# A two-layer decoder step on eight cores: the output projection of the state-space layer cut into 512x512 blocks, three of them multiplied inside the group loop, low halves issued ahead of waits, and one block multiplied whole in fp32

## The chip, the cores and the metric

One Trainium2 chip, all 8 cores. Each core runs the same program without talking to the others: the even cores take one 128-token chunk each of a 512-token prompt (with the chunks before it, for the state), the odd cores take two single-token samples each. The time is the device time in microseconds (us) of the slowest core; three runs of the kernel before gave 550.34, 550.39 and 552.77 us, median 550.39.

Engine names: PE is TensorE (PEld its weight load), DVE is VectorE, ACT is ScalarE, POOL is GpSimd, SP is the engine that issues the weight transfers.

## The reference

Everything is float32. The stages that matter here:

```python
# layer 0: state-space mixer (mamba2), 8 groups of 256 columns, inner width 2048
proj = h @ w_in                       # z, x, B, C, dt
conv, silu, scan ...                  # y for each group
y = y * silu(z)
yg = yg * rsqrt(mean(yg*yg) + eps)    # per group of 256
out = (yg.reshape(b, l, 2048) * norm_g) @ w_out      # the output projection, 2048 x 1024
x = x + out
# MLP 0: h2 = rmsnorm(x); x = x + relu(h2 @ w_up)**2 @ w_down     (1024 -> 4096 -> 1024)
# layer 1: chunk MLP mixer (gelu, gating), then MLP 1, then the final rmsnorm
```

Also returned: the new state of every group, the last convolution rows, and the v rows of layer 1.

## The kernel before, in words

**Weights.** All large weights come as 120 blocks of 128x2048 floats (1 MB), in one order: blocks 0 to 23 are the input projection (three per group: B and C, x, z), 24 to 31 the output projection, 32 to 63 MLP 0, 64 to 87 layer 1, 88 to 119 MLP 1. SP issues one transfer per block, strictly in that order, into raw buffers: a ring of 7, and four extra ones (`EXTRA`) in space that the group loop gives back at its end. Each transfer waits until the block that held its buffer before has been split (`raw_slot`).

**Split.** A float32 product is made of three products of a rounded type: ACT copies the block to its high half (`prepare` of ACT, line 921), DVE subtracts to get the low half (`prepare` of DVE, line 1182, or `make_low` of POOL for three blocks, line 443), and PE multiplies high x high, high x low and low x high (`three`, line 531). The halves live in three buffers, from the output projection on in four (`split_buffer`; the fourth lies in the tile `h`). A block's twelve 512-column products are its PE work.

**Group loop.** Iteration g multiplies five units of group g (B, C, x, x, z) into three PSUM banks in turn, and between them PE does the scan of group g-1 in four pieces (`scan_1` to `scan_4`). ACT and DVE do the convolution (`tap0`, `taps`), the scan's vector work (`scan_exps`, `scan_inputs`, `scan_decays`, `add_earlier`, `gate_y`, `states`) and the norm of y (`y_squares`, `y_root`, `norm_y`, `y_high`, `y_low`), and split three blocks.

**Tail of the loop.** After iteration 7 PE multiplies the output projection, block by block: `w_out(0)` to `w_out(5)` with the four scan pieces of group 7 between them, then the last two by `accumulate_last`, half a row of the result after the other. Block 24+j holds rows 256j to 256j+255 of `w_out` and all 1024 columns, so it needs y of group j alone, and fills two PSUM banks (`ACC`). Then `add_products` adds to x, `to_features` transposes x, and MLP 0 begins. Every engine runs its own list in order; semaphores (`yz_done`, `ylo_done`, `st_add`, ...) tie them.

Of the kernel before, what the change touches and what calls it, by code (L numbers as in the profile page):

```python
# [20 lines left out]
P = 128  # L21
# [33 lines left out]
EXTRA = ((31,), (34, 43), (37, 46), (38, 47))  # L55
W_IN = BUFS * GROUPS
W_OUT = DI // (2 * P)
# [26 lines left out]

def split_buffer(b):

    n = b - W_IN  # L90
    if n < BUFS:
        return b % BUFS, b - BUFS if b >= BUFS else None
    return n % (BUFS + 1), b - BUFS - 1 if n > BUFS else None
# [26 lines left out]
def program(nc):  # L120
# [25 lines left out]
    with ctx:  # L146
# [72 lines left out]
        tokmask = carve(1, NC)  # L219
        cnext = carve(32, 2, TAPS - 1)  # L220
        dt_e = carve(NC, HEADS)
        a_parts = carve(2, HEADS)
# [85 lines left out]
        unit_done, tap0_done, tap_done, silu_done = sem("unit_done"), sem("tap0_done"), sem("tap_done"), sem("silu_done")  # L308
        z_done, rows_kept = sem("z_done"), sem("rows_kept")
# [29 lines left out]

        def bank_free(engine, u):  # L340
            if u < 3:
                engine.wait_ge(h_lo_done, KT if u else 1)
                return
            g, i = divmod(u - 3, 5)
            if i == 4:
                engine.wait_ge(z_done, g + 1)
                if g:

                    engine.wait_ge(yroot_done, g)
            elif i == 1:  # L350
                engine.wait_ge(c_summed, g + 1)
            else:
                engine.wait_ge(tap_done, 3 * (4 * g + i + 1))

        def used(engine, b):
# [3 lines left out]
            if b < W_IN:  # L359
                engine.wait_ge(unit_done, 5 * (b // 3) + (2, 4, 5)[b % 3])  # L360
            else:
                engine.wait_ge(w_used, b - W_IN + 1)
# [15 lines left out]
        def low_made(engine, b):  # L378
# [3 lines left out]
            else:  # L382
                engine.wait_ge(lo_done, b + 1 - sum(q < b for q in POOL_LOWS))

        def unit_bank(g, i):
            return (5 * g + i) % 3
# [4 lines left out]
        def conv_tile(g, i):  # L391

            return (16 + g, 24 + g, 2 * g, 2 * g + 1)[i]

# [9 lines left out]
        def _(sp):  # L404
# [35 lines left out]
        def _(pool):  # L440
            def make_low(b):
                pool.wait_ge(hi_done, b + 1)
# [48 lines left out]
            pool.dma_start(conv_out, conv_rows[:, :, :]).then_inc(conv_stored, 16)  # L491
            pool.wait_ge(st_add, GROUPS)
# [34 lines left out]
        def _(pe):  # L527
# [185 lines left out]
            def accumulate_last(b, left, tile, norm):  # L713

                for half in range(2):
                    for j in range(2):
                        block_ready(b + j)
                        if norm == 0 and j == 1:
                            pe.wait_ge(ylo_done, GROUPS)
# [11 lines left out]
            def to_features(n, half):  # L731

                pe.wait_ge(x_added, 2 * n + half + 1)
                if n == 0:
                    pe.wait_ge(st_add, GROUPS)
                    pe.wait_ge(yz_done, GROUPS)
                else:
                    pe.wait_ge(a_lo_done, (0, FC, FC + W_CM)[n])
                for k in range(4):
                    c0 = (4 * half + k) * P  # L740
                    mm = pe.transpose(x_tile(4 * half + k), x[:, c0:c0 + P], ident[:, :])
                mm.then_inc(hT_tr, 1)

            def w_out(j):
                pe.wait_ge(ylo_done, j + 1)
                accumulate(B_OUT + j, (yT_hi, yT_lo), 2 * j, j == 0)

            for g in range(GROUPS):
                for i in range(5):
# [15 lines left out]
                    elif i > 1 and i < 4:  # L765
                        (scan_2, scan_3)[i - 2](g - 1)

            pe.wait_ge(tap_done, 3 * (4 * GROUPS - 1))
            pe.wait_ge(z_done, GROUPS)
            w_out(0)  # L770
            scan_1(GROUPS - 1)
            scan_4(GROUPS - 2)
            w_out(1)
            scan_2(GROUPS - 1)
            w_out(2)
            scan_3(GROUPS - 1)
# [130 lines left out]
        def _(act_e):  # L907
            split = [0]

            def prepare(end):  # L910

                for b in range(split[0], min(end + 1, BLOCKS)):
                    landed(act_e, b)
# [3 lines left out]
                    elif b >= W_IN:  # L917
# [101 lines left out]
            def y_high(g):  # L1019
                act_e.wait_ge(yn_done, 2 * g + 2)  # L1020
                nc.scalar.activation(yT_hi[:, 2 * g:2 * g + 2, :], y_work[:, :, :], ACT.Copy).then_inc(yhi_done, 1)

            for g in range(GROUPS):
# [19 lines left out]
                prepare(3 * g + 4)  # L1043
# [3 lines left out]
                prepare(3 * g + 5)  # L1047
# [3 lines left out]
            prepare(B_OUT + 3)  # L1051
            scan_exps(GROUPS - 1)
            prepare(B_OUT + 4)
            y_root(GROUPS - 2)
            prepare(B_OUT + 5)
            y_high(GROUPS - 2)
            prepare(B_OUT + 6)
            y_squares(GROUPS - 1)
            prepare(B_OUT + 7)
# [3 lines left out]
            def norm(n, third):  # L1063
# [3 lines left out]
                for k in range(KT):  # L1067
# [104 lines left out]
        def _(dve):  # L1172
            split = [0]

            def prepare(end):

                for b in range(split[0], min(end + 1, BLOCKS)):
                    if b in POOL_LOWS:
                        continue
                    dve.wait_ge(hi_done, b + 1)  # L1180
# [161 lines left out]
            def norm_y(g):  # L1342
# [286 lines left out]
```

## Time and profile before

The profile is one execution on its slowest core, core 4: that execution took 551.29 us, the span of core 4 was 549.6 us, the cores' spans ran from 542.7 to 549.6.

| | busy us | share of the span |
|---|---|---|
| PE | 521.6 | 95% |
| PEld | 434.1 | 79% |
| DVE | 449.0 | 82% |
| ACT | 397.7 | 72% |
| POOL | 56.5 | 10% |

Weights are read at 247 GB/s over the span as a whole. The chain that ended last is 56% PE, 17% DMA, 12% ACT and 10% DVE. A busy share is an average over stages; the stretches below show what each stage waits for. "Idle before" in brackets is the time in which the engine stood still just ahead of the instruction, with the instruction that ended it.

### The profile page before, as it was taken

The numbers are of one execution on the slowest core, as the hardware profiler recorded it, in microseconds if no ns is written. First come the engines' busy times: TensorE is split into PE (matmuls) and PEld (weight loads), VectorE is DVE, ScalarE is ACT, GpSimd is POOL, SyncE is SP. The second block draws the span as 40 slices with busy tenths as digits, with TensorE's granted clock in tenths as the row PEclk, the third lists the DMA queues.
The fourth block names the chain that finished last, engine by engine and source line by source line (L and its number), as shares of the span: only waits on it lengthen the run. The fifth ranks groups of instructions, "written<-read, shape, count | busy, mean of one in ns | idle before, by whom it ended". The sixth has DMA issues, their size and how long they took to land.

```text
span 549.6 us, 7204 instructions; the slowest of 8 cores (542.7 to 549.6 us)
## 1 busy us (share of the span) xinstructions
PE 521.6 (95%) x2700; PEld 434.1 (79%) x2700; DVE 449.0 (82%) x554; ACT 397.7 (72%) x453; POOL 56.5 (10%) x64
## 2 busy tenths in 40 slices
PE   3999899999999999998899999999999999989995
PEld 3789788888888888886678888887778777777774
DVE  2777899898989898988779888869798868877774
ACT  5667567575757676678398887879986799777772
POOL 1201201010101011110210050030000030000000
PEclk9999999999999999999999999999999999999998
DMA  8895334344344434649969999999999999999951
GB/s 201 318 343 199 147 116 154 119 150 125 143 126 144 138 131 141 204 170 308 333 205 320 354 335 334 346 342 339 345 333 326 348 350 341 341 337 336 339 179 38
DMA packets 21555, 136.00 MB, mean 247 GB/s; under 512 B 3040, under 2 KB 3824, under 8 KB 6160
## 3 DMA queue, kind: packets, MB, share of 16 engines
q1 hardware_dynamic: 19584, 129.53, 70.0%
q0 software_dynamic: 1936, 6.00, 3.4%
q8 instruction: 22, 0.36, 0.3%
q14 instruction: 13, 0.11, 0.1%
HBM read 132.69 MB, written 2.79 MB: 247 GB/s over the span
## 4 chain that ended last, share of the span: by engine, by line
PE 56%; DMA 17%; ACT 12%; DVE 10%; issue 3%; SPq 0%; ACTq 0%; DVEq 0%
PE ps L531 43%; DMA w_raw<-w_blocks 15%; ACT w_hi L921 6%; DVE w_lo L1182 5%; ACT h L921 2%; PE ps L665 2%; PE ps L628 2%; DMA x<-x_in 2%; DVE h L1182 2%; PE ps L656 1%; PE ps L684 1%; PE ps L687 1%; DVE h L1439 1%; PE ps L559 1%; PE ps L803 1%
## 5 line engine op out<-in xcount | busy, mean ns | idle before, releaser
L1182 DVE TENSOR_TENSOR w_lo<-w_raw,w_hi 128x2048 fp32r<-128x2048 f32 (+1 forms) x89 | 202.0, 2280 | 29.2 <-ACT w_hi L921 28.7
L531 PE MATMUL ps<-w_hi,h 128*128 128x512 f32 (+1 forms) x656 | 197.1, 374 | 5.8 <-DVE h L1439 5.5
L921 ACT ACTIVATE w_hi<-w_raw 128x2048 fp32r<-128x2048 f32 (+1 forms) x92 | 174.6, 1902 | 28.2 <-DMA w_raw<-w_blocks 25.5
L531 PEld LDWEIGHTS ps<-w_hi,h 128*128 128x128 f32 x656 | 119.6, 188 | 31.9 <-DVE h L1439 9.5
L531 PE MATMUL ps<-w_lo,h 128*128 128x512 f32 (+1 forms) x328 | 121.1, 369 | 0.0
L531 PE MATMUL ps<-h,w_hi 128*128 128x512 f32 x368 | 115.5, 395 | 0.0
L531 PEld LDWEIGHTS ps<-h,w_hi 128*128 128x128 f32 x368 | 68.0, 188 | 13.4
L531 PE MATMUL ps<-h,w_lo 128*128 128x512 f32 x184 | 71.7, 390 | 0.0
L531 PEld LDWEIGHTS ps<-w_lo,h 128*128 128x128 f32 x328 | 61.9, 189 | 9.6
L531 PE MATMUL ps<-h 128*128 128x512 f32 x264 | 66.6, 399 | 0.9 <-DVE h L1182 0.8
L1182 DVE TENSOR_TENSOR h<-w_raw,h 128x2048 fp32r<-128x2048 f32 x21 | 48.1, 2290 | 14.0 <-ACT h L921 14.0
L531 PEld LDWEIGHTS ps<-h 128*128 128x128 f32 x264 | 48.1, 188 | 11.3 <-DVE h L1182 1.7
L1262 DVE SCALAR_TENSOR_TENSOR arena<-ps,feat_sb,arena 128x511 f32<-128x511 f32 (+2 forms) x72 | 53.7, 745 | 1.7
L921 ACT ACTIVATE h<-w_raw 128x2048 fp32r<-128x2048 f32 x21 | 40.0, 1907 | 4.4 <-DMA w_raw<-w_blocks 4.4
L531 PEld LDWEIGHTS ps<-h,w_lo 128*128 128x128 f32 x184 | 34.5, 188 | 7.4
L980 ACT ACTIVATE arena<-ps,feat_sb 128x512 f32<-128x512 f32 x24 | 18.6, 776 | 24.3 <-PE ps L531 19.8
L443 POOL TENSOR_TENSOR w_lo<-w_raw,w_hi 128x2048 fp32r<-128x2048 f32 x3 | 14.5, 4836 | 80.7 <-ACT w_hi L921 80.7
L1042 ACT ACTIVATE arena<-ps 128x256 f32<-128x256 f32 x8 | 3.1, 384 | 26.4 <-PE ps L531 26.4
L1439 DVE TENSOR_TENSOR h<-ps,h 128x512 fp32r<-128x512 f32 x20 | 13.7, 684 | 5.3 <-ACT h L1085 5.3
L1085 ACT ACTIVATE h<-ps 128x512 fp32r<-128x512 f32 x20 | 11.9, 595 | 8.4 <-PE ps L803 8.2
L482 POOL DMA_DIRECT2D arena<-hstate x8 | 4.6, 576 | 125.4 <-DVE arena L1318 125.4
L993 ACT ACTIVATE arena<-arena 128x512 f32<-128x512 f32 (+1 forms) x32 | 16.6, 541 | 0.1
(208 smaller groups left out, 659.0 us busy)
## 6 DMA issues: line engine op xcount, KB each, us to landing
w_raw<-w_blocks SPq DMA_DIRECT2D x112, 1024.0 KB, 15.3
arena<-w_blocks SPq DMA_DIRECT2D x7, 1024.0 KB, 9.6
arena<-hstate POOLq DMA_DIRECT2D x8, 256.0 KB, 3.1
st_out<-arena POOLq DMA_DIRECT2D x8, 256.0 KB, 3.0
arena<-x_in SPq DMA_DIRECT2D x3, 512.0 KB, 7.0
w_raw<-w_blocks SPq DMA_DIRECT2D x2, 512.0 KB, 12.0
arena<-vg POOLq DMA_DIRECT2D x1, 1024.0 KB, 18.6
x<-x_in SPq DMA_DIRECT2D x1, 512.0 KB, 9.2
```

The lines of the kernel that those rows point to most:

```text
L443: nc.gpsimd.tensor_tensor(low(b), raw(b), high(b).bitcast(F32), ALU.subtract).then_inc(pool_lo_done, 1)
L531: mm = pe.matmul(out, left[a], right[b], start=first and n == 0, stop=last and n == 2)
L559: mm = pe.matmul(ps[:, B_DECAY, :], w_dt2[:, k, :], h[:, part, k, :], start=k == 0 and part == 0, stop=k == KT - 1 and part == 1)
L628: pe.matmul(ps[:, bank, 0:2 * (TS - t0)].rearrange("p (a t) -> p a t", a=2), w[0][:, k, P:2 * P], h[:, :, k, t0:TS], start=k == 0, stop=False)
L665: pe.matmul(ps[:, B_BTR, GD:2 * GD], b_tok[:, c, :], xdt[:, c, :], start=c == 0, stop=c == NC - 2)
L921: nc.scalar.activation(high(b)[:, cols], raw(b)[:, cols], ACT.Copy).then_inc(hi_done, 1)
L980: nc.scalar.activation(act_tile(g, i), src, ACT.Identity, bias=feat[:, c0 + 4:c0 + 5], scale=feat[:, c0 + 3:c0 + 4]).then_inc(tap0_done, 1)
L993: nc.scalar.activation(act_tile(g, i), act_tile(g, i), ACT.Silu).then_inc(silu_done, 1)
L1085: nc.scalar.activation(aT(h_hi, j), ps[:, TR + j % 2, :].rearrange("p (k t) -> p k t", t=CH), ACT.Copy)\
L1182: nc.vector.tensor_tensor(low(b)[:, cols], raw(b)[:, cols], high(b)[:, cols].bitcast(F32), ALU.subtract).then_inc(lo_done, 1)
L1262: nc.vector.scalar_tensor_tensor(out=dst, in0=src, scalar=feat[:, c0 + tap:c0 + tap + 1], in1=dst, op0=ALU.mult, op1=ALU.add).then_inc(tap ...
L1439: nc.vector.tensor_tensor(aT(h_lo, j), ps[:, TR + j % 2, :].rearrange("p (k t) -> p k t", t=CH), aT(h_hi, j).bitcast(F32), ALU.subtract).t ...
```

## The change

The same products are summed, in another cut and order.

- **Blocks of 512x512.** A block of the output projection is now 512 rows by 512 columns, `("o", p, half)`: pair p of groups (2p and 2p+1), half of the columns. It fills one bank.
- **Three blocks in the loop.** (0,0), (0,1) and (1,0) are multiplied in iterations 4, 5 and 6, behind the third unit and `scan_2`, in a bank of the unit ring; `add_out` of DVE adds them to x at once. A block is split in addition in each of these iterations. The unit ring and the split buffers follow the new lists `UNITS` and `PROJ_RELEASES`.
- **Tail.** The order on PE is (1,1), `scan_4(6)`, `scan_1(7)`, (2,0), `scan_2(7)`, the first half of (3,0), `scan_3(7)`, the first half of (3,1), `scan_4(7)`, (2,1), and the rest of (3,0) and (3,1) with the first transposes of x between.
- **One block whole.** Block (3,0), number 29, is neither split by ACT nor by DVE: PE multiplies the raw block by y in plain fp32, four products of 512 columns.
- **Low halves ahead of waits.** DVE makes the low halves of the blocks up to (3,1) ahead of `scan_inputs(7)`; POOL makes that of block 33 ahead of its wait for `st_add`.
- **Moved behind.** `states(7)` on DVE goes behind `add_products(0)`; the waits for `st_add` go from `to_features` to `rows_to_features` and to ACT's sum of squares of x. ACT's `y_root(6)` goes ahead of `scan_exps(7)`, which costs another table of functions ahead of `y_root(7)`.
- **Extra raw buffers.** They now serve blocks 29; 36 and 45; 39 and 48; 40 and 49 (before: 31; 34 and 43; 37 and 46; 38 and 47).

```diff
-EXTRA = ((31,), (34, 43), (37, 46), (38, 47))
+EXTRA = ((29,), (36, 45), (39, 48), (40, 49))
+O_AT = {4: (0, 0), 5: (0, 1), 6: (1, 0)}
+def projection_order():
+    for g in range(GROUPS):
+        order += [("bc", g), ("x", g)] + ([("o", *O_AT[g])] if g in O_AT else []) + [("z", g)]
+    return order + [("o", 1, 1), ("o", 2, 0), ("o", 3, 0), ("o", 3, 1), ("o", 2, 1)]
...
 # POOL
             pool.dma_start(conv_out, conv_rows[:, :, :]).then_inc(conv_stored, 16)
+            make_low(B_MLP0 + 1)
             pool.wait_ge(st_add, GROUPS)
...
 # PE
             def to_features(n, half):
                 if n == 0:
-                    pe.wait_ge(st_add, GROUPS)
                     pe.wait_ge(yz_done, GROUPS)
+                    pe.wait_ge(cdec_done, GROUPS)
+                    pe.wait_ge(dec_done, GROUPS)
+            def out_products(p, half, bank, k0, k1, start, stop):
+                b = o_block(p, half)
+                if b == WHOLE:
+                    landed(pe, b)
+                    q = raw(b).rearrange("p (k n) -> p k n", k=4)
+                    for k in range(k0, k1):
+                        pe.wait_ge(yn_done, 2 * g + 2)
+                        mm = pe.matmul(ps[:, bank, :], normed(g)[:, k % 2, :], q[:, k, :], ...)
+                ...
+                block_ready(b)
+                for k in range(k0, k1):
+                    pe.wait_ge(ylo_done, 2 * p + k // 2 + 1)
+                    mm = three(ps[:, bank, :], ...)
...
 # ACT, iteration g
-                prepare(3 * g + 3)
-                tap0(g, 3)
-                silu(g, 2)
+                prepare_next()
+                if g in O_AT:
+                    silu(g, 2)
+                    prepare_next()
+                    tap0(g, 3)
...
 # ACT, norm of x
                 act_e.wait_ge(x_added, 2 * n + 2)
+                if n == 0:
+                    act_e.wait_ge(st_add, GROUPS)
                 nc.scalar.activation(junk[:, 0, :], x[:, :], ACT.Square, accum_out=ss[:, 4 + n:5 + n]).then_inc(ss_done, 1)
...
 # DVE, iteration g
-                prepare(3 * g + 3)
+                prepare_next()
+                if g in O_AT:
+                    add_out(g)
+                    prepare_next()
                 taps(g, 3)
```

**DVE, from the gating of group 7 to the first low half of MLP 0.** Line 1334 and 1340 are `gate_y(7)`, 1182 a low half, 1344 to 1353 the norm and low part of y, 1318 and 1324 `states(7)`, 1421 the sum into x, 1408 the low features. Before:

```order
L1334 SCALAR_TENSOR_TENSOR arena<-arena,feat_sb,ps 128x128 x2
L1340 TENSOR_TENSOR arena<-arena,ps 128x256
L1182 TENSOR_TENSOR w_lo<-w_raw,w_hi 128x2048 x3
L1344 RECIPROCAL arena<-arena 128x128
L1348 SCALAR_TENSOR_TENSOR arena<-arena,feat_sb 128x128 x2
L1353 TENSOR_TENSOR yT_lo<-arena,yT_hi 128x256
L1182 TENSOR_TENSOR h<-arena,h 128x2048
L1318 TENSOR_TENSOR arena<-arena 128x512
L1324 TENSOR_TENSOR arena<-arena,ps 128x512
L1182 TENSOR_TENSOR w_lo<-w_raw,w_hi 128x2048
L1421 TENSOR_TENSOR x<-x,ps 128x512
```

The same stretch after the change (1431 and 1437 gate, 1279 low half, 1441 to 1450 norm, 1536 sum into x, 1520 low features, 1415 and 1421 `states(7)`):

```order
L1431 SCALAR_TENSOR_TENSOR arena<-arena,feat_sb,ps 128x128 x2
L1437 TENSOR_TENSOR arena<-arena,ps 128x256
L1441 RECIPROCAL arena<-arena 128x128
L1445 SCALAR_TENSOR_TENSOR arena<-arena,feat_sb 128x128 x2
L1450 TENSOR_TENSOR yT_lo<-arena,yT_hi 128x256
L1279 TENSOR_TENSOR w_lo<-w_raw,w_hi 128x2048
L1536 TENSOR_TENSOR x<-x,ps 128x512
L1520 SCALAR_TENSOR_TENSOR h<-ps,feat_sb,h 128x128 x4
L1536 TENSOR_TENSOR x<-x,ps 128x512
L1520 SCALAR_TENSOR_TENSOR h<-ps,feat_sb,h 128x128 x4
L1415 TENSOR_TENSOR arena<-arena 128x512
L1421 TENSOR_TENSOR arena<-arena,ps 128x512
```

Three low halves behind the gating are gone from here, one of two ahead of the sum into x is gone, and `states(7)` stands behind the features of x.

**ACT, from the exponentials of group 7 to the high half of block 32.** Line 1005 and 1008 are the exponentials, 1016 `y_root`, 1021 `y_high`, 1012 `y_squares(7)`, 921 a high half. Before:

```order
L1005 ACT_TABLE_LOAD
L1005 ACTIVATE arena<-ps 128x512
L1008 ACTIVATE arena<-arena 128x512
L921 ACTIVATE w_hi<-w_raw 128x2048
L1016 ACT_TABLE_LOAD
L1016 ACTIVATE arena<-ps,eps 128x128
L921 ACTIVATE w_hi<-w_raw 128x2048
L1021 ACTIVATE yT_hi<-arena 128x256
L921 ACTIVATE w_hi<-w_raw 128x2048
L1012 ACTIVATE arena<-arena 128x256
L921 ACTIVATE h<-arena 128x2048
L1016 ACTIVATE arena<-ps,eps 128x128
```

The same stretch after the change (1088, 1091 exponentials, 1106 `y_high`, 1004 high half, 1095 `y_squares(7)`, 1154 the square root that loads the table, 1099 `y_root(7)`):

```order
L1088 ACT_TABLE_LOAD
L1088 ACTIVATE arena<-ps 128x512
L1091 ACTIVATE arena<-arena 128x512
L1106 ACTIVATE yT_hi<-arena 128x256
L1004 ACTIVATE h<-w_raw 128x2048
L1004 ACTIVATE w_hi<-w_raw 128x2048
L1095 ACTIVATE arena<-arena 128x256
L1154 ACT_TABLE_LOAD
L1154 ACTIVATE root<-eps 128x1
L1099 ACTIVATE arena<-ps,eps 128x128
```

Two high halves instead of four stand here, and the table of square roots is loaded behind `y_squares(7)`, not ahead of it.

## Rows read from the trace of the kernel before

**Rows 1.** The page: DMA busy, in tenths, 40 slices of the span.

```profile
DMA  8895334344344434649969999999999999999951
```

**Rows 2.** Windows: us, PE, PEld, DVE, ACT, POOL busy, clock, DMA share, GB/s.

```profile
199.64:226.81 27.17, 27.17 (x168) 23.64 (x167) 24.07 (x44) 18.20 (x27) 3.16 (x4) 1.00 0.48 156
260.00:264.00 4.00, 4.00 (x16) 3.24 (x15) 3.12 (x2) 0.08 (x1) 0.00 (x0) 0.68 1.01 348
280.00:284.00 4.00, 3.99 (x18) 2.98 (x17) 3.45 (x3) 3.97 (x4) 0.00 (x0) 1.00 0.17 33
500.00:520.00 20.00, 17.90 (x82) 14.16 (x81) 15.40 (x9) 14.61 (x12) 0.00 (x0) 1.00 1.00 336
```

**Rows 3.** SP's issues of weight blocks: start, us to the last, what, count.

```profile
281.24 0.33 SPq L431 DMA_DIRECT2D arena<-w_blocks  x1
...
292.71 223.08 SPq L431 DMA_DIRECT2D w_raw<-w_blocks  x72
```

**Rows 4.** The chain that ended last, its end: start, us, what.

```profile
527.03 1.93 ACT w_hi L921
...
531.93 3.02 PE ps L531 x12
```

**Rows 5.** Timeline of PE, loop's end to MLP 0: start, us, what.

```profile
239.22 0.47 PE L531 MATMUL ps<-w_hi,yT_hi 128*128 128x512 f32 x1 [0.52 <-issue]
...
242.05 0.40 PE L646 MATMUL ps<-yT_hi,ones 128*128 128x512 f32 x1
...
258.86 0.50 PE L531 MATMUL ps<-w_hi,yT_hi 128*128 128x512 f32 x1 [2.07 <-DVE w_lo L1182]
...
273.21 0.66 PE L741 MATMUL ps<-ident,x 128*128 128x128 f32 x4 [1.09 <-DVE x L1421]
...
287.77 0.50 PE L531 MATMUL ps<-w_hi,h 128*128 128x512 f32 x1 [0.33 <-DVE h L1439]
```

**Rows 6.** Timeline of PE: three plain fp32 products of 256 columns.

```profile
118.02 1.46 PE L665 MATMUL ps<-arena 128*128 128x256 f32 x6
```

**Rows 7.** Timeline of ACT, loop's end and norm of x.

```profile
238.74 0.38 ACT L1042 ACTIVATE arena<-ps 128x256 f32<-128x256 f32 x1 [3.41 <-PE ps L531]
...
251.12 1.28 ACT L1016 ACT_TABLE_LOAD   x1
252.41 0.37 ACT L1016 ACTIVATE arena<-ps,eps 128x128 f32<-128x128 f32 x1
...
256.59 0.40 ACT L1012 ACTIVATE arena<-arena 128x256 f32<-128x256 f32 x1
...
278.48 1.05 ACT L1078 ACTIVATE arena<-x 128x1024 f32<-128x1024 f32 x1
```

**Rows 8.** Window: `scan_inputs(7)` to the end of `gate_y(7)`.

```profile
245.49:256.43 10.94, 10.89 (x67) 8.75 (x65) 8.82 (x16) 10.88 (x14) 0.00 (x0) 1.00 0.99 283
```

**Rows 9.** Timeline of DVE, loop's end to block 36.

```profile
239.10 0.69 DVE L1324 TENSOR_TENSOR arena<-arena,ps 128x512 f32<-128x512 f32 x1
...
264.32 0.95 DVE L1344 RECIPROCAL arena<-arena 128x128 f32<-128x128 f32 x1 [1.20 <-ACT arena L1016]
...
266.75 2.29 DVE L1182 TENSOR_TENSOR h<-arena,h 128x2048 fp32r<-128x2048 f32 x1
...
270.27 2.28 DVE L1182 TENSOR_TENSOR w_lo<-w_raw,w_hi 128x2048 fp32r<-128x2048 f32 x1
272.47 0.68 DVE L1421 TENSOR_TENSOR x<-x,ps 128x512 f32<-128x512 f32 x1
...
278.88 2.28 DVE L1182 TENSOR_TENSOR w_lo<-arena,w_hi 128x2048 fp32r<-128x2048 f32 x1
...
284.82 2.29 DVE L1182 TENSOR_TENSOR w_lo<-w_raw,w_hi 128x2048 fp32r<-128x2048 f32 x1 [0.75 <-ACT w_hi L921]
```

**Rows 10.** Core 0: its span, and its issue of block 43.

```profile
core 0: 542.7 us, clock 0.998
279.04 0.33 SPq L431 DMA_DIRECT2D arena<-w_blocks  x1
```

More of the change, by code:

```diff
@@ L82, in raw_slot, with release_order, o_block, highs @@
     return n % RAWS, ring[n - RAWS] if n >= RAWS else None
-def split_buffer(b):
[L90 to L93, printed above, removed]
+def projection_order():
+    order = []
+    for g in range(GROUPS):
+        order += [("bc", g), ("x", g)] + ([("o", *O_AT[g])] if g in O_AT else []) + [("z", g)]
+    return order + [("o", 1, 1), ("o", 2, 0), ("o", 3, 0), ("o", 3, 1), ("o", 2, 1)]
+def release_order():
+    order = []
+    for g in range(GROUPS):
+        order += [("bc", g)] + ([("o", *O_AT[g])] if g in O_AT else []) + [("x", g), ("z", g)]
+    return order + [("o", 1, 1), ("o", 2, 0), ("o", 2, 1), ("o", 3, 0), ("o", 3, 1)]
+PROJ_ORDER = projection_order()
+PROJ_RELEASES = release_order()
+O_RELEASES = [what for what in PROJ_RELEASES if what[0] == "o"]
+WHOLE = PROJ_ORDER.index(("o", 3, 0))
+SPARE = PROJ_ORDER.index(("o", 2, 1))
+def o_block(p, half):
+    return PROJ_ORDER.index(("o", p, half))
+def split_buffer(b):
+    if b < BUFS:
+        return b, None
+    if b == SPARE:
+        return BUFS, None
+    released = [PROJ_ORDER.index(what) for what in PROJ_RELEASES]
+    released.remove(WHOLE)
+    n = b - (b > WHOLE) - (BUFS if b < SPARE else BUFS + 1)
+    before = released[n] if n < len(released) else n + 1
+    return split_buffer(before)[0], before
+def highs(b):
+    return b + 1 - (b > WHOLE)
 def mlp_order():
@@ L337, in program @@
         block = ctx.enter_context(nc.Block())
+        UNITS = []
+        for g in range(GROUPS):
+            UNITS += [(g, 0), (g, 1), (g, 2)] + ([(g, "o")] if g in O_AT else []) + [(g, 3), (g, 4)]
         def bank_free(engine, u):
@@ L382, in low_made @@
             else:
-                engine.wait_ge(lo_done, b + 1 - sum(q < b for q in POOL_LOWS))
+                engine.wait_ge(lo_done, highs(b) - sum(q < b for q in POOL_LOWS))
         def unit_bank(g, i):
-            return (5 * g + i) % 3
+            return UNITS.index((g, i)) % 3
         OWN = (MAIN, 4, MAIN, MAIN)
@@ L1020, in y_high, with prepare_next @@
                 act_e.wait_ge(yn_done, 2 * g + 2)
-                nc.scalar.activation(yT_hi[:, 2 * g:2 * g + 2, :], y_work[:, :, :], ACT.Copy).then_inc(yhi_done, 1)
+                if g == GROUPS - 2:
+                    act_e.wait_ge(tr_done, GROUPS)
+                nc.scalar.activation(yT_hi[:, 2 * g:2 * g + 2, :], normed(g), ACT.Copy).then_inc(yhi_done, 1)
+            def prepare_next():
+                prepare(split[0])
             for g in range(GROUPS):
@@ L1456, in _ @@
             add_products(0, B_MLP0 - 1)
+            states(GROUPS - 1)
             mlp(B_MLP0, 0, 0)
@@ L1539 @@
     blocks = []
-    for g in range(GROUPS):
+    for kind, g, *rest in PROJ_ORDER:
         b0 = 2 * DI + g * N
-        blocks.append(tiles(np.concatenate([w_in[:, b0:b0 + N], w_in[:, b0 + GROUPS * N:b0 + GROUPS * N + N]], axis=1)))
-        blocks.append(tiles(w_in[:, DI + g * GD:DI + (g + 1) * GD]))
-        blocks.append(tiles(w_in[:, g * GD:(g + 1) * GD]))
-    blocks += [tiles(w_o[256 * j:256 * j + 256]) for j in range(W_OUT)]
+        if kind == "bc":
+            blocks.append(tiles(np.concatenate([w_in[:, b0:b0 + N], w_in[:, b0 + GROUPS * N:b0 + GROUPS * N + N]], axis=1)))
+        elif kind == "x":
+            blocks.append(tiles(w_in[:, DI + g * GD:DI + (g + 1) * GD]))
+        elif kind == "z":
+            blocks.append(tiles(w_in[:, g * GD:(g + 1) * GD]))
+        else:
+            blocks.append(tiles(w_o[512 * g:512 * g + 512, 512 * rest[0]:512 * rest[0] + 512]))
     def halves(order, of):
```

155 lines of the change are left out of this document (99 added, 56 removed).

## The prediction

> **What bounds the kernel now.** I read the slices of the page first, then the windows by stage, then SP's issues, then the end of the chain of waits. The reader is to see two stages that are limited by different things. In the group loop, up to about 239 us, PE has no gap and the transfers are half idle: in the iteration of [rows 2] PE is busy 27.17 of 27.17 us, DVE 24.07, and the DMA share is 0.48. From about 281 us on it is the other way: the DMA digits of [rows 1] stay at 9, and at 500 to 520 us the share is 1.00 while PE has 2.10 us of gaps in 20 [rows 2]. The chain ends with a block's split, from 527.03, and PE behind it at 531.93 [rows 4]: PE at the end waits for weights. Where does the unbroken stream begin? The window 280 to 284 has a DMA share of 0.17 [rows 2], and SP issues block 43 at 281.24 [rows 3]: it had waited for the raw buffer of block 34, whose low half starts at 278.88 [rows 9]. From there on the engines of the DMA have no rest. The 72 issues from 292.71 take 223.08 us, so 71 steps of 3.14 us a block [rows 3], against 2.83 us of PE work a block [rows 5]. So the end moves by what the start of this stream moves, counted in blocks. Work that is taken off PE or DVE counts only as far as it makes that start earlier.
>
> **The change part by part.**
>
> *Three blocks in the loop.* A block of twelve products took 239.22 to 242.05, 2.83 us [rows 5]. PE is full there [rows 2], so the loop grows by 3 x 2.83 = 8.5 us. On DVE each of the three iterations gets a low half (2.28) and a sum into x (0.68) [rows 9], 2.96 us, against 2.83 of more length and 3.1 us of slack (27.17 - 24.07) [rows 2]; ACT gets 1.9 and has 9 us of slack. PE needs the last unit's end for z at 238.74 [rows 7]; now at 247.2. If DVE were not to keep up, up to 1 us an iteration would be lost; I take nothing, the nearest row being a PE without any gap.
>
> *The tail up to y of group 7.* Before, PE set the pace here: five blocks stood between the scan pieces, with a stall of 2.07 us for a low half [rows 5], and behind it the granted clock fell: 0.68 on the mean from 260 to 264 us [rows 2], that is the lower of its two levels (1.2 GHz of 2.4) for a good part. Now PE has less than DVE, so the pace is DVE's. From `scan_inputs(7)` to `gate_y(7)` it was busy 8.82 us [rows 8], one low half among it. Now three are (numbers 28, 30, 31), so 8.82 - 2.28 + 6.84 = 13.4 us without a gap, from the end of `states(6)`, 239.79 + 8.5 = 248.3 [rows 9], to 261.7. Block 28 starts the row, so `scan_1(7)` and `scan_exps(7)` lie beside it. Then ACT: squares 0.40, the table 1.29, a one-column root and the root of y, each at most 0.37 [rows 7], with `scan_4(7)` beside the table: the reciprocal of `norm_y(7)` starts at about 264.3. Before it started at 264.32 [rows 9]. The 8.5 us of the loop are just paid back here. Bounds: with gaps in DVE as wide as in the old stretch (10.94 - 8.82 = 2.1 [rows 8]) 2.1 later; if ACT has the table loaded during its wait, 1.3 earlier. I take 264.3.
>
> The Trainium skill (ScalarE: Activation LUTs, "What ACT_TABLE_LOAD costs") counts about 2.66 us for a switch of tables, 1.28 of it the load and the rest a drain. Here the load takes 1.28 and the root starts right behind it, 251.12 and 252.41 [rows 7]: the trace shows no drain. By the page the norm would be 1.4 us later and the gain below would be smaller by that.
>
> *The plain block.* Three plain products of 256 columns plus their weights take 1.30 us (118.02 to 119.32, 0.43 each) [rows 6], so four of 512 columns take 3.5, against 2.83: PE loses 0.6, between `scan_2` and `scan_3` and behind (2,1), where DVE sets the pace, so it costs nothing. It spares DVE 2.28 us, which is in the count above (three low halves, not four), and ACT 1.9.
>
> *From y of group 7 to x.* Before: low half of block 31 at 266.75, `states(7)` behind it, low half of block 32 at 270.27, sum into x at 272.47 [rows 9]. Now the first two are gone from here: 270.27 - 266.75 = 3.52 us, so x at 268.95. (Of these 3.52 `states(7)` is what the low half leaves, 1.3.) On PE (2,1) and the products of group 7 end at about 268, so a gap of 1 us before the transposes; at 273.21 there was one of 1.09 with no fall of the clock behind it [rows 5].
>
> *Behind x.* `states(7)` now stands before the low half of block 34, and ACT's sum of squares waits for it. Before, that sum was at 278.48 [rows 7], 6.0 us behind the sum into x; now it starts at 6.4 (278.88 - 272.47 [rows 9]) + 1.4 = 7.8. From there to the low half of block 36 it was 284.82 - 278.48 = 6.34 us. So that half is at 268.95 + 7.8 + 6.3 = 283.1 to 285.4. PE's first down block starts 0.7 behind, at 286.1, against 287.77 [rows 5]: 1.7 us earlier. So of 3.5 us this move gives back 1.8.
>
> *The transfers.* With the new extra buffers SP issues block 44 behind the low half of 34 (about 279), and 45 must wait for that of block 36, 285.4; 46 to 48 follow within what the stream needs. All up to 44 have landed or nearly so. A stream that starts with 45 at 285.4 is worth one that starts with 43 at 285.4 - 2 x 3.14 = 279.1; before it was 281.24. That is 2.1 us. PE is 1.7 us earlier and has 2.10 us of gaps to close in 500 to 520 alone [rows 2], so the transfers decide.
>
> *Low half of block 33 on POOL.* It is made from about 268 to 273; PE wants it at 275. Hidden, and so it was.
>
> **Sum.** +8.5 (loop) - 8.5 (tail) - 3.5 (x) + 1.8 (states) for PE; for the stream -2.1. Bounds for the stream's gain: 0 (2.1 us of gaps in DVE) to 3.4 (no table wait). How much of the end goes with it? Core 0 issued block 43 at 279.04 and its span was 542.7 [rows 10], against 281.24 and 549.6: 6.9 us for 2.2. Step for step it is 2.1, by that row up to 6.6. I take 2.5, near the lower end, since the bandwidth explains one to one only. 551.29 - 2.5 = 548.8 for the profiled execution; it lay 0.9 above the median of 550.39, to which I put the gain: 547.9 us.
>
> **The rivals.**
>
> *A, more than one to one (544.4).* Core 4 lost clock behind the 2.07 us stall [rows 2, 5] and started its stream late; core 0, with a mean clock of 0.998, started it 2.2 us earlier and ended 6.9 us earlier [rows 10]. Without the stall all cores start like core 0. For it: that row. Against it: cores differ in more than this. Time: 550.4 - 6 = 544.4.
>
> *B, nothing (550.4).* SP is strictly in order, so block 45 behind block 36 holds up 46 too. If block 36's low half slips by 2.1 us (a gap in DVE's row, or the drain above), the stream starts as late as before. For it: the chain x, `states`, squares, block 35, relu, block 36 has no slack. Against it: each link has its row.
>
> *C, slower (556.8).* The 8.5 us of the loop are paid by PE and not paid back: if ACT and DVE in the tail wait for each other as long as before, y of group 7 keeps its distance from z (264.32 - 238.74 = 25.6 us), the reciprocal is at 272.8, the stream's start 8.5 - 2.1 = 6.4 us later than before. It decides once DVE's row of 13.4 us has more than 2.1 us of gaps; beyond 4.9 the change is slower than the bound below. Against it: what made the distance was PE's queue of blocks.
>
> **How the numbers follow.** Forecast, a gain of 1 to 4 us: 0.42, its own range 546.4 to 549.4. A: 0.25. B: 0.20, 0.03 of it for the drain. C and lesser forms of it: 0.13. A measurement of this kernel tells about 0.5% from no change, 2.75 us, so below 547.6 is faster and above 553.1 slower. Faster: A and 0.20 of the forecast, 0.45. Same: 0.22 of the forecast and B, 0.42. Slower: 0.13. Range: 543.8 to 552.4; outside are the far end of A and most of C.
>
> **What would show it.** Iterations 4 to 6 of 30.0 us with PE full; the reciprocal of group 7 at 264.3, x at 269, no product of 0.43 us in the tail; the low half of 36 at 283 and block 45's issue at 285.4 with a DMA share well under 1 just before, and 1.00 from there; the first down block at 286.1. It is wrong if PE has gaps in iterations 4 to 6, if DVE has gaps of over 2 us between `scan_inputs(7)` and `gate_y(7)`, or if these times hold and the end does not move with them.

## The result: 1.4 us faster, and the profile after

The changed kernel took 549.49 us (median of 15 runs, from 547.87), the kernel before 550.82 in 15 runs beside it. The ratio is 0.9974, 95% interval 0.9962 to 0.9987: a gain of 1.4 us, between 0.7 and 2.1. A second comparison, on another chip (run a0_after), gave 0.9963 [0.9945, 0.9980]. The forecast was 547.9 us, a gain of 2.5. The time lies in its range, but the gain is a little over half of the forecast, and under the 0.5% for which the largest of its three chances stood. The ratios here and below leave out the executions in which the cores of one die had a lower clock and took some per cent longer.

What the page says in slices, after; the DMA digits answer to [rows 1]:

```profile
span 547.8 us, 7207 instructions; the slowest of 8 cores (542.9 to 547.8 us)
...
PE 519.2 (95%) x2696; PEld 430.5 (79%) x2696; DVE 448.2 (82%) x556; ACT 396.9 (72%) x454; POOL 57.4 (10%) x64
...
PE   3999999999999999999889999999999999889985
...
DMA  7997354535365684729889999999999999999931
```

From the 22nd slice on the transfers are busy without a break, as before. Single steps are best read on core 4, whose rows stood ahead of the prediction. That core began 0.85 us earlier this time (the first z at 74.95 against 75.80), so 0.85 is to be added to each time below before it is held against a forecast. The windows of core 4 (columns as in [rows 2]):

```profile
260.00:264.00 4.00, 3.58 (x18) 2.72 (x17) 1.68 (x4) 2.16 (x4) 0.00 (x0) 1.00 0.20 68
...
284.00:288.00 4.00, 3.37 (x15) 2.67 (x15) 4.00 (x5) 3.97 (x5) 0.00 (x0) 1.00 0.39 127
288.00:292.00 4.00, 4.00 (x20) 3.30 (x19) 3.70 (x3) 4.00 (x3) 0.00 (x0) 1.00 1.02 291
...
500.00:520.00 20.00, 17.83 (x79) 14.08 (x79) 15.91 (x9) 14.75 (x12) 0.00 (x0) 1.00 1.01 335
```

The granted clock of 0.68 at 260 to 264 us [rows 2] is gone: 1.00. The stream of transfers starts between 284 and 288, and at 500 to 520 PE still waits for weights, 2.17 us of 20.

ACT on core 4: the starts of z in iterations 3 to 6 and of the last z, then the table load ahead of the last root.

```profile
129.27 0.38 ACT L1137 ACTIVATE arena<-ps 128x256 f32<-128x256 f32 x1 [3.41 <-PE ps L587]
...
159.13 0.39 ACT L1137 ACTIVATE arena<-ps 128x256 f32<-128x256 f32 x1 [3.93 <-PE ps L587]
...
189.02 0.38 ACT L1137 ACTIVATE arena<-ps 128x256 f32<-128x256 f32 x1 [3.93 <-PE ps L587]
...
218.89 0.38 ACT L1137 ACTIVATE arena<-ps 128x256 f32<-128x256 f32 x1 [3.93 <-PE ps L587]
...
246.05 0.38 ACT L1137 ACTIVATE arena<-ps 128x256 f32<-128x256 f32 x1 [1.61 <-PE ps L587]
...
261.18 1.28 ACT L1154 ACT_TABLE_LOAD   x1
262.47 0.20 ACT L1154 ACTIVATE root<-eps 128x1 f32<-128x1 f32 x1
```

DVE on core 4, from the last z to block 36:

```profile
247.02 4.49 DVE L1279 TENSOR_TENSOR w_lo<-w_raw,w_hi 128x2048 fp32r<-128x2048 f32 x2
...
257.45 2.29 DVE L1279 TENSOR_TENSOR h<-w_raw,h 128x2048 fp32r<-128x2048 f32 x1 [0.33 <-ACT h L1004]
...
260.29 0.42 DVE L1437 TENSOR_TENSOR arena<-arena,ps 128x256 f32<-128x256 f32 x1
262.96 0.95 DVE L1441 RECIPROCAL arena<-arena 128x128 f32<-128x128 f32 x1 [2.25 <-ACT arena L1099]
...
265.39 2.28 DVE L1279 TENSOR_TENSOR w_lo<-w_raw,w_hi 128x2048 fp32r<-128x2048 f32 x1
267.60 0.68 DVE L1536 TENSOR_TENSOR x<-x,ps 128x512 f32<-128x512 f32 x1
...
281.85 2.29 DVE L1279 TENSOR_TENSOR w_lo<-arena,w_hi 128x2048 fp32r<-128x2048 f32 x1 [0.75 <-ACT w_hi L1004]
```

SP on core 4, the issues of blocks 45, 46 and 47, and 48 with 49; and PE at the plain block and at the first down block:

```profile
284.22 0.33 SPq L487 DMA_DIRECT2D arena<-w_blocks  x1
284.64 2.81 SPq L487 DMA_DIRECT2D w_raw<-w_blocks  x2
291.91 2.53 SPq L487 DMA_DIRECT2D arena<-w_blocks  x2
```

```profile
255.53 1.88 PE L808 MATMUL ps<-arena 128*128 128x512 f32 x4
...
264.71 1.96 PE L808 MATMUL ps<-arena 128*128 128x512 f32 x4
...
284.80 0.50 PE L587 MATMUL ps<-w_hi,h 128*128 128x512 f32 x1 [0.63 <-DVE h L1554]
```

The end of the chain of waits, core 6, answers to [rows 4]:

```profile
494.44 17.41 DMA w_raw<-w_blocks
511.87 1.92 ACT w_hi L1004
...
525.23 1.91 ACT w_hi L1004
...
530.11 3.03 PE ps L587 x12
```

It ends as before: a transfer of 17.4 us, the split of a block, PE behind it.

### The profile page after: what moved, and what is told of

Read it like the earlier page. It is cut to its first block, busy times and chain, and to the rows that moved or that the text cites. A ratio compares the mean times of both kernels' runs of the same rounds, so it can differ in the third digit from the quotient of the medians.

```text
span 547.8 us, 7207 instructions; the slowest of 8 cores (542.9 to 547.8 us)
## 1 busy us (share of the span) xinstructions
PE 519.2 (95%) x2696; PEld 430.5 (79%) x2696; DVE 448.2 (82%) x556; ACT 396.9 (72%) x454; POOL 57.4 (10%) x64
## 4 chain that ended last, share of the span: by engine, by line
PE 63%; DMA 14%; ACT 11%; DVE 9%; issue 3%; SPq 0%; ACTq 0%; DVEq 0%
PE ps L587 49%; DMA w_raw<-w_blocks 12%; ACT w_hi L1004 4%; DVE w_lo L1279 4%; ACT h L1004 2%; PE ps L721 2%; PE ps L684 2%; PE ps L712 2%; DMA arena<-x_in 1%; DVE h L1279 1%; PE ps L740 1%; PE ps L743 1%; PE ps L884 1%; PE ps L615 1%; PE ps L686 1%
## 5 line engine op out<-in xcount | busy, mean ns | idle before, releaser
L1279 DVE TENSOR_TENSOR w_lo<-w_raw,w_hi 128x2048 fp32r<-128x2048 f32 (+1 forms) x87 | 197.1, 2277 | 40.0 <-ACT w_hi L1004 39.5
L587 PE MATMUL ps<-w_hi,h 128*128 128x512 f32 (+1 forms) x656 | 199.6, 377 | 8.9 <-DVE h L1554 8.0
L1004 ACT ACTIVATE w_hi<-w_raw 128x2048 fp32r<-128x2048 f32 (+1 forms) x90 | 170.5, 1900 | 24.5 <-DMA w_raw<-w_blocks 21.4
L587 PEld LDWEIGHTS ps<-h,w_hi 128*128 128x128 f32 x368 | 68.1, 188 | 13.4
L587 PE MATMUL ps<-h 128*128 128x512 f32 x264 | 64.8, 392 | 1.5 <-DVE h L1279 1.4
L587 PEld LDWEIGHTS ps<-h 128*128 128x128 f32 x264 | 49.3, 188 | 12.9 <-DVE h L1279 2.2
L1279 DVE TENSOR_TENSOR h<-w_raw,h 128x2048 fp32r<-128x2048 f32 x23 | 52.6, 2288 | 5.5 <-ACT h L1004 5.5
L1004 ACT ACTIVATE h<-w_raw 128x2048 fp32r<-128x2048 f32 x23 | 43.9, 1909 | 4.9 <-DMA w_raw<-w_blocks 4.4
```

The lines of the kernel that those rows point to most:

```text
L587: mm = pe.matmul(out, left[a], right[b], start=first and n == 0, stop=last and n == 2)
L1004: nc.scalar.activation(high(b)[:, cols], raw(b)[:, cols], ACT.Copy).then_inc(hi_done, 1)
L1279: nc.vector.tensor_tensor(low(b)[:, cols], raw(b)[:, cols], high(b)[:, cols].bitcast(F32), ALU.subtract).then_inc(lo_done, 1)
```

## The experiments

Every run is compared with the kernel before on the same chip; three chips were used (before: 555.1, 550.2 and 554.0 us), so the ratios are compared, not the times. Where a time is "in the mean", it is the mean over the 8 cores of the profiled execution. Block 45's issue is always SP's first row "arena<-w_blocks" behind 279 us.

**Where does the stream's start count?** s1_delay and u4_half hold block 45 back on SP, and change nothing else.

```diff
# SP, loop over blocks
                     low_made(sp, before)
+                    if b == 45:
+                        low_made(sp, 38)      # u4_half: 37
```

> The changed kernel with one more wait on SP: block 45 is issued behind the low half of block 38 instead of 36. Nothing else moves, so the unbroken stream of transfers starts some 5 us later (low half of 38 ends at 288.8 in the profile after, that of 36 at 283.7) while PE, DVE and ACT have the same times up to about 300 us. Theory (the start of the stream sets the end, one to one): issue of block 45 at about 289, time 549.4 + 5.1 = 554.5 us. Rival 1 (the end follows the stream only in part, as the measured 1.4 us for 2.1 us suggests): 549.4 + 3.4 = 552.8. Rival 2 (PE sets the end): 549.4, no change.

s1_delay: 45 issued at 289.84 in the mean, 5.6 us later than the 284.25 of the changed kernel; ratio 1.0054 [1.0032, 1.0075], that is 4.4 us over the changed kernel's 0.9974.

> The changed kernel with block 45 held until the low half of block 37 is made, 287.2 and not 284.3 on core 0: 2.9 us later, where the run s1_delay held it about 5.3 us and cost 4.4 us. Theory A (one for one in the time that the transfer engines stand dry): 2.4 to 2.9 us more than the changed kernel, 1.0012 to 1.0021 of the kernel before. Theory B (a step: a small delay is absorbed by slack in the stream): 0.5 us or less, 0.9975.

u4_half: 288.25 in the mean, 4.0 us later; ratio 1.0006 [0.9986, 1.0026], 1.8 us over the changed kernel. Core 0 of the changed kernel first, then of u4_half, then of s1_delay (windows as above):

```profile
284.00:288.00 4.00, 3.40 (x15) 2.55 (x14) 4.00 (x5) 3.97 (x5) 0.00 (x0) 1.00 0.61 213
288.00:292.00 4.00, 4.00 (x19) 3.31 (x18) 4.00 (x3) 4.00 (x3) 0.00 (x0) 1.00 1.04 395
```

```profile
284.00:288.00 4.00, 3.37 (x15) 2.47 (x14) 4.00 (x5) 3.97 (x4) 0.00 (x0) 1.00 0.12 41
288.00:292.00 4.00, 4.00 (x20) 3.30 (x19) 4.00 (x2) 4.00 (x4) 0.00 (x0) 1.00 0.67 262
```

```profile
284.00:288.00 4.00, 3.37 (x15) 2.67 (x15) 4.00 (x5) 3.97 (x5) 0.00 (x0) 1.00 0.02 4
288.00:292.00 4.00, 4.00 (x20) 3.30 (x19) 4.00 (x3) 4.00 (x3) 0.00 (x0) 1.00 0.38 98
```

PE, DVE and ACT do the same work in these windows; the transfers alone stand dry (share 0.61, 0.12, 0.02 in the first, 1.04, 0.67, 0.38 in the second), and the end moves. So the stream decides: "PE sets the end" is out by s1_delay, and "a small delay is absorbed" is out by u4_half, whose 1.8 us has an interval of 0.5 to 3.1. How much of a delay reaches the end these two do not settle alone: 4.4 us (3.0 to 5.8) for 5.6 agrees with one to one and with two thirds, and 1.8 for 4.0 is under one to one.

**The parts of the change.** s3_split splits block 29 as all others, s7_tail puts the three blocks of the loop back into the tail, s2_states puts `states(7)` back behind y of group 7.

```diff
# s3_split
-WHOLE = PROJ_ORDER.index(("o", 3, 0))
+WHOLE = -1
# s7_tail
-O_AT = {4: (0, 0), 5: (0, 1), 6: (1, 0)}
+O_AT = {}
+            out_products(0, 0, ACC, 0, 4, True, False)    # and (0, 1), (1, 0), (1, 1) in the tail
# s2_states, DVE
             y_low(GROUPS - 1)
+            states(GROUPS - 1)
...
             add_products(0, B_MLP0 - 1)
-            states(GROUPS - 1)
```

> The changed kernel with block 29 split like every other, no plain fp32 product. Theory: DVE's unbroken row from scan_inputs(7) to gate_y(7) gets a fourth low half, 2.28 us, so y of group 7, the sum into x and block 45's issue are 2.2 us later, and the time is 549.4 + 1.5 to 2.2 = 550.9 to 551.6, as much as before. Rival (the split would have been hidden, as DVE waits 2.25 us for the root of y anyway): 549.4.

> The changed kernel with no block of the output projection in the group loop: all eight in the tail, (0,0) ahead of scan_4(6) and (0,1), (1,0), (1,1), (2,0) between scan_1(7) and scan_2(7); plain block and states(7) as in the changed kernel. Theory (the loop's 8.5 us are paid on PE either way, the gain comes from the order of DVE and from what is taken off it): scan_2(7) at the same time as in the changed kernel, DVE's row about 1 us later because high halves wait for their buffers, time about 550.4. Rival (blocks between the scan pieces are what made the tail long): y of group 7 some 4 us later, time 552 to 553.

> The changed kernel with states(7) put back ahead of the low half of block 32 on DVE. Theory (the chain to block 36's low half runs through ACT's sum of squares, which waits for st_add): the sum into x is 1.4 us later, but the sum of squares comes 6.0 us behind it and not 7.9, so block 45 is issued 0.4 us earlier than in the changed kernel, and the time is 549.0, the same within what can be told. Rival (what counts is the sum into x): 1.4 us later, 550.8.

Measured: s3_split 0.9993 [0.9974, 1.0011], 1.0 us over the changed kernel, with intervals that overlap; block 45 at 287.39, 3.1 us later. On core 4 the third low half stands in DVE's row and everything behind it is 2.17 us later (the reciprocal at 265.13, not 262.96):

```profile
251.30 2.29 DVE L1278 TENSOR_TENSOR w_lo<-w_raw,w_hi 128x2048 fp32r<-128x2048 f32 x1
...
265.13 0.95 DVE L1440 RECIPROCAL arena<-arena 128x128 f32<-128x128 f32 x1 [2.26 <-ACT arena L1098]
```

So the plain block is worth one low half of DVE, as the prediction counted it, and the rival (the split hidden in DVE's wait) is out by the trace: the wait of 2.26 us still stands ahead of the reciprocal. On core 4 block 45 goes out 2.17 us later (286.39 for 284.22); why it is 3.1 in the mean was not looked for. s7_tail 0.9995 [0.9974, 1.0016], 1.2 us over, again with intervals that overlap, as expected; its rival's 552 to 553 is out. Block 45 is at 286.90: three blocks in the loop lengthen it by 8.1 us, and still bring the stream's start 2.6 us forward. s2_states 0.9960 [0.9942, 0.9978], not to be told from the changed kernel, with block 45 at 284.62: moving `states(7)` gives and takes the same, as expected, and the rival's 550.8 (a ratio of 0.9999) is out.

**A stream that starts earlier still.** s4_late puts `states(7)` behind the low half of block 34 and frees the sum of squares of its wait; s5_low32 also makes the low half of block 32 ahead of the last norm of y; s6_table also loads the table ahead of the squares.

```diff
# s4_late: ACT, norm of x (sq is a part of arena that is free by then)
-                if n == 0:
-                    act_e.wait_ge(st_add, GROUPS)
-                nc.scalar.activation(junk[:, 0, :], x[:, :], ACT.Square, ...
+                nc.scalar.activation(sq, x[:, :], ACT.Square, ...
# DVE
             add_products(0, B_MLP0 - 1)
+            prepare(B_MLP0 + 2)
             states(GROUPS - 1)
# s5_low32 in addition, DVE
             gate_y(GROUPS - 1)
+            prepare(B_MLP0)
             norm_y(GROUPS - 1)
# s6_table in addition, ACT: the one-column root ahead of y_squares(7), not behind it
```

> The changed kernel with states(7) behind the low half of block 34 on DVE, and with ACT's sum of squares of x writing its squares to a space that does not wait for st_add. Theory (the chain from x to block 36's low half sets the stream's start, and the stream's start the end): the sum of squares starts 6.0 us behind the sum into x and not 7.9, block 45 is issued 1.8 us earlier, PE's gap of 1.36 us ahead of block 34 is gone; ratio to the kernel before 0.9941 at one to one, 0.995 at two thirds. Rival (the stream was only nominally set by this chain): 0.9974, as the changed kernel.

> s4_late with the low half of block 32 ahead of norm_y(7) on DVE, in the 2.25 us in which DVE waits for the root of y. Theory: the sum into x no longer waits for that low half but for PE's plain products of group 7, 1.2 us earlier than in s4_late; block 45 another 1.2 us earlier, ratio 0.992 at one to one, 0.9935 at two thirds. Rival (DVE late into norm_y(7), so nothing won): as s4_late.

> s5_low32 with the load of the table of roots ahead of y_squares(7) on ACT, in its 1.5 us of waiting. Theory: the root of y is ready 0.9 us earlier, but DVE is at the low half of block 32 until then, so the same as s5_low32 within 0.1%. Rival (the table counts): 0.0015 lower than s5_low32.

Measured: 0.9999 [0.9980, 1.0018], 1.0023 [1.0004, 1.0043], 1.0028 [1.0002, 1.0053]. The expectations of s4_late and s5_low32 fell; s6_table was no different from s5_low32, as expected of it. Block 45 went out earlier (283.68, 282.81, 282.53), and yet the kernels were slower than the changed one. The lead itself is smaller than expected, 0.6 us for s4_late and not 1.8: the sum of squares no longer waits for `states(7)`, but `rstd` of DVE now stands behind it, and ACT waits 1.18 us for that (core 0):

```profile
278.57 0.69 ACT L1200 ACTIVATE arena<-ps,rstd 128x512 f32<-128x512 f32 x1 [1.18 <-DVE rstd L1547]
```

The traces also say why the end came later. ACT and SP of s4_late, core 0:

```profile
281.64 0.58 ACT L1181 ACTIVATE h<-ps 128x512 fp32r<-128x512 f32 x1
286.14 0.23 ACT L1194 ACTIVATE conv_rows<-conv_rows 128x32 fp32r<-128x32 f32 x1 [3.92 <-DMA conv_rows<-b_cm]
...
284.14 0.33 SPq L487 DMA_DIRECT2D arena<-w_blocks  x1
284.56 6.34 SPq L487 DMA_DIRECT2D w_raw<-w_blocks  x2
295.41 2.53 SPq L487 DMA_DIRECT2D arena<-w_blocks  x2
```

ACT stands 3.92 us for a small transfer, the bias columns of the multilayer part, and behind it is the high half of block 37. So SP's pair 46 and 47 takes 6.34 us, not 2.81, and 48 goes out at 295.41, not 291.67. POOL issues these columns behind its own wait for `st_add`, that is behind `states(7)`. The changed kernel first, then s4_late, core 0:

```profile
276.67 0.54 POOL L552 DMA_DIRECT2D conv_rows<-b_cm  x1 [0.27 <-issue]
```

```profile
279.27 0.54 POOL L552 DMA_DIRECT2D conv_rows<-b_cm  x1 [0.28 <-issue]
```

In the changed kernel they land just in time: in its trace ACT waits nothing on seven cores and 0.33 us on core 4. In s5_low32 it waits 2.49 to 4.24 us, on every core. To test that, u1_bias, u2_late_bias and u3_low32_bias are the changed kernel, s4_late and s5_low32 with the transfer issued early:

```diff
# POOL
+            pool.wait_ge(conv_stored, 16)
+            pool.dma_start(b_cols, b_cm_in...).then_inc(b_landed, 16)
             make_low(B_MLP0 + 1)
             pool.wait_ge(st_add, GROUPS)
             pool.dma_start(st_out[GROUPS - 1], ...)
-            pool.wait_ge(conv_stored, 16)
-            pool.dma_start(b_cols, b_cm_in...).then_inc(b_landed, 16)
```

> The changed kernel, with one transfer moved on the Pool queue: the bias columns of the multilayer part are fetched ahead of the low half that Pool makes, not behind the last state. In the changed kernel they land about 5 us after an issue at 276.7 on core 0, by 282, just before ScalarE's use at 282.3, so nothing waits for them. Theory A (nobody waits there): the same time as the changed kernel, 0.9968 of the kernel before, within 0.1%. Theory B (on some cores of some executions it does come late): up to 0.7 us less, 0.9955.

> The run s4_late (last state behind the low half of block 34, sum of squares without a wait) with the bias columns fetched early. In s4_late ScalarE stood 3.3 to 4.1 us for these columns, ahead of the high half of block 37, and the transfers of blocks 46 and 47 went out 3 to 3.5 us later. Theory A (that wait alone spoiled it, and the stream goes one for one): block 45 at 283.7 as there, 0.6 us ahead of the changed kernel, and 0.9957. Theory B (an earlier stream is worth nothing): 0.9968 at best. Theory C (something else of s4_late costs): near its 0.9999.

> The run s5_low32 (as before, and the low half of block 32 ahead of the last norm of y) with the bias columns fetched early. There block 45 went out at 282.4 to 283.7, 1.5 us ahead of the changed kernel in the mean, and ScalarE stood 2.5 to 4.2 us for the columns. Theory A (one for one from the stream's start once that wait is gone): 1.5 us less than the changed kernel, 0.994. Theory B (earlier is worth nothing): 0.9968. Theory C (the wait was not what cost): 1.002 as there.

Measured: 0.9979 [0.9959, 0.9999], 0.9964 [0.9946, 0.9982] and 0.9935 [0.9912, 0.9958]. In the changed kernel the early fetch is worth nothing that can be told (theory A; the 0.9955 of theory B is outside the interval). In s4_late it turns 0.9999 into 0.9964; block 45 was at 284.32, no earlier than in the changed kernel, so this run cannot tell theory A from B, and C is out. In s5_low32 it turns 1.0023 into 0.9935, 4.8 us (3.2 to 6.5) for one transfer of 16 KB issued earlier: theory A, with B and C out. u3_low32_bias, core 0 and core 4:

```profile
253.30 0.54 POOL L549 DMA_DIRECT2D conv_rows<-b_cm  x1 [5.24 <-DMA conv_out<-conv_rows]
...
282.31 0.33 SPq L487 DMA_DIRECT2D arena<-w_blocks  x1
282.73 2.81 SPq L487 DMA_DIRECT2D w_raw<-w_blocks  x2
289.61 2.53 SPq L487 DMA_DIRECT2D arena<-w_blocks  x2
```

```profile
280.95 0.57 ACT L1181 ACTIVATE h<-ps 128x512 fp32r<-128x512 f32 x1
281.42 0.22 ACT L1194 ACTIVATE conv_rows<-conv_rows 128x32 fp32r<-128x32 f32 x1
```

No wait at the columns, the pair takes 2.81 us again, and block 48 goes out 2.1 us earlier than in the changed kernel on core 0, 1.3 us in the mean. u3_low32_bias beats both kernels, by 3.6 us and by about 2.

**All runs in one table.**

| run | block 45 issued, mean of cores, us | ratio to before | 95% interval |
|---|---|---|---|
| u3_low32_bias | 282.98 | 0.9935 | 0.9912 to 0.9958 |
| changed kernel | 284.25 | 0.9974 | 0.9962 to 0.9987 |
| a0_after (the same) | 284.39 | 0.9963 | 0.9945 to 0.9980 |
| u2_late_bias | 284.32 | 0.9964 | 0.9946 to 0.9982 |
| s2_states | 284.62 | 0.9960 | 0.9942 to 0.9978 |
| u1_bias | 284.77 | 0.9979 | 0.9959 to 0.9999 |
| s7_tail | 286.90 | 0.9995 | 0.9974 to 1.0016 |
| s3_split | 287.39 | 0.9993 | 0.9974 to 1.0011 |
| u4_half | 288.25 | 1.0006 | 0.9986 to 1.0026 |
| s1_delay | 289.84 | 1.0054 | 1.0032 to 1.0075 |

> The changed kernel itself, beside the next three on the same chip. Both theories: 0.9974 of the kernel before, as measured.

a0_after agrees with that: 0.9963, with 0.9974 inside its interval.

A straight line through the ten, weighted by their intervals and with a ratio turned into time by 550.8 us, has a slope of 0.73 us of time for each us of issue (0.56 to 0.90). It mixes chips, and the runs of one chip share the kernel before that they are divided by. Lines through the runs of one chip alone have 0.96 (0.67 to 1.25; s1_delay, s2_states, s3_split, s7_tail) and 0.67 (0.37 to 0.96; the three with early columns and u4_half), together 0.81 (0.61 to 1.02). So one to one is not ruled out; clearly more than that is. The three runs with a stall at the bias columns lie off it: for s5_low32 it would give 0.9945, and 1.0023 was measured.

## Why the prediction was right or wrong, point by point

- **What bounds the kernel: right.** Only the transfers' start was moved in s1_delay and u4_half, and the time followed, by 4.4 and 1.8 us.
- **Loop, +8.5: nearly.** The iterations with a block took 29.86, 29.89 and 29.87 us (between the starts of z above); iteration 7, without one, took 27.16: 2.7 each, 8.1 in all. PE had no gap in them, so DVE kept up.
- **Tail, paid back: right, to 0.5 us.** DVE's row ran from 247.02 to 260.71, 13.69 us against 13.4, with one gap of 0.33. The reciprocal is at 262.96 + 0.85 = 263.8; forecast 264.3. From z it is 16.9 us, before 25.6. Rival C asked for 25.6 and is out.
- **Table load: right.** The load takes 1.28 us and the next instruction starts 1.29 behind its start (261.18, 262.47), so this trace too differs from the drain that the Trainium skill (ScalarE: Activation LUTs, "What ACT_TABLE_LOAD costs") counts in; by it the root would have started 1.4 us later.
- **Plain block: too cheap, without effect.** Two plain products of 512 columns took 1.88 and 1.96 us, so four take 3.84; 3.5 were forecast. PE had the time on core 4: x still waited for DVE's low half of block 32. What it spares on DVE was tested by s3_split.
- **x and `states(7)`: right.** x at 267.60 + 0.85 = 268.45 (268.95), block 36's low half at 282.7 (283.1), block 45 at 285.07 (285.4), first down block at 285.65 (286.1). The shift of 0.3 to 0.5 is the loop's and the tail's.
- **Stream, -2.1: right.** In the mean over the cores block 43 went out at 280.14 before, and block 45 at 284.25 now, which is worth 284.25 - 6.28 = 277.97: 2.17 us earlier. The bytes agree: from 320 to 500 us the changed kernel has read 0.6 to 0.8 MB more per core than the one before at the same time, some 2 us at 340 GB/s.
- **How much of it reaches the end: the step that failed.** The prediction had a stream that starts 2.1 us earlier, raised that to 2.5 us for the end, a factor of 1.2 where the bandwidth gave it one to one, and gave 0.25 to rival A's 6, because core 0 had started its stream 2.2 us before core 4 and ended 6.9 before it [rows 10]. What the runs showed in its place is a factor of at most about one: 0.73 by the ten runs, 0.81 (0.61 to 1.02) within a chip. So 2.17 is worth 1.6 to 1.8 us; 1.4 (0.7 to 2.1) and 2.0 (1.1 to 3.0) were measured. The row of the cores was no such factor. In the changed kernel core 1 issued block 45 a whole microsecond later than core 4, and ended 1.7 us earlier (the spans, then core 1's issue; core 4's, at 284.22, stands above):

```profile
core 1: 544.7 us, clock 0.999
core 4: 546.4 us, clock 0.997
```

```profile
285.18 0.33 SPq L487 DMA_DIRECT2D arena<-w_blocks  x1
```

Over the 8 cores of before the issue and the span went together (correlation 0.89), over the 8 of after against each other (-0.48). In the other nine runs on the line they went together again (0.27 to 0.90), in s1_delay with 6.3 us of span for 1 us of issue. So within an execution late cores do tend to end late, but by far more than a start moved on all cores moves the end: something else goes along with a core's start, and the runs do not show what. Rival A's other reason, the clock lost behind the stall, holds in part: before, the five cores that lost clock there issued block 43 at 280.57 in the mean, the three that did not at 279.43. But core 0 had the same stall, 2.10 us, so to take the stall away was no way to make all cores start like core 0.

With the 0.20 of the forecast's 0.42 that lay below 547.6 us, rival A made "faster by over 0.5%" the likeliest of the three, and the interval of the main comparison excludes that.
- **Rival B's chain, "no slack": half seen.** I looked at the chain from x to block 36 and not at the small transfer on POOL's queue that hangs on `states(7)` too, though the change moves `states(7)` behind it. It cost 0.33 us at most in the changed kernel, and spoiled the three runs that moved `states(7)` once more.

What stays open is whether a part of the start is lost on the way to the end. The bytes read show little loss. For the changed kernel the lead over the kernel before is 0.97 MB at 292 us, 0.78 at 300 and 0.6 to 0.8 from there to 520, where it still is worth 1.9 us (mean over the cores, summed from the GB/s of the windows). The rate of the stream differs between the chips, so the other runs are best held against a run of their own chip. s1_delay starts its stream 5.2 us behind s2_states; it is 1.6 MB behind at 300 us, 1.8 at 320 and 1.5 to 1.7 from 340 to 520, that is 4.5 to 5.2 us at 340 GB/s. u4_half starts 3.5 us behind u1_bias; it is 1.05 MB behind at 300, 1.2 at 320 and 0.8 to 1.1 from 340 to 520, 2.4 to 3.5 us. This holds although SP issues block 48 of s1_delay and u4_half at 292.14 and 292.81 in the mean, only 0.5 and 1.2 us behind the changed kernel's 291.61: what counts is how long the transfers stood dry, not the later issues. In time, s1_delay ends 5.2 us (3.6 to 6.7) behind s2_states and u4_half 1.5 us (-0.1 to 3.0) behind u1_bias. The first is one to one; whether the second shows a real loss near the end, these intervals do not tell.

## What to carry to other kernels

If a stage is bound by an unbroken stream of transfers, count every edit ahead of it only by what it does to the stream's first held-back issue, and expect the end to move by about that and not by more. A difference between two cores of one execution is not the effect of the one quantity in which you see them differ: change that quantity alone on all cores before you take a factor from it. When a step is moved behind others, list all that waits for its semaphore on every queue, the small transfers first: a late one of 16 KB can cost more than the move brings.

## What the runs showed of the hardware

- A stall of PE and the granted clock: before, core 4 had a gap of 2.07 us [rows 5] and a granted clock of 0.68 at 260 to 264 us [rows 2]. All 8 cores had this gap, 2.07 to 2.11 us, but only five of them a fall of the clock behind it: cores 1, 2, 4, 5 and 7, to between 0.60 and 0.78 in the lower of the windows 256 to 260 and 260 to 264; cores 0, 3 and 6 stayed at 1.00. Core 0 (start, us, what, gap ahead; then the window as in [rows 2]):

```profile
257.96 0.47 PE L531 MATMUL ps<-w_hi,yT_hi 128*128 128x512 f32 x1 [2.10 <-DVE w_lo L1182]
...
260.00:264.00 4.00, 4.00 (x22) 3.33 (x21) 3.70 (x5) 0.60 (x2) 0.00 (x0) 1.00 0.99 326
```

  After, the gaps of core 4 from 246 to 290 us are 0.42, 0.97, 0.23, 1.34 and 0.63 us, and no core has a fall from 244 to 292 us, as the prediction's sign (no slow product in the tail) asked.
- The 16 KB of the bias columns took 5.3 us from issue to landing in the changed kernel (core 6) and 6.9 in s4_late (core 0, 279.27 to 286.14). The same bytes differ by 1.6 us; from core 0's issue at 276.67 in the changed kernel to 279.27, 2.6 us later, the landing is an estimated 4.2 us later, if core 0 needed core 6's 5.3.
- Four plain fp32 products of 512 columns took 3.84 us, the twelve of a split block 2.83: leaving the split out costs PE 1.0 us and saves DVE 2.2 (and ACT its high half, 1.90).
